# Hybrid attention and SSD layer on eight cores: PSUM operands for three vector steps, one more piece width in the opening, four more raw weight buffers, and a new order of steps

### Which function is being tuned?

```python
def layer(x):                                   # x: (1, 1024, 1024) float32
    h = rms_norm(x, norm_gain)
    q, k, v, z_a, z_s, xbc, dt_raw, gate_pre = split(h @ w_in)
    # branch A: attention over a window of two 64-token chunks, with sinks
    o_a = window_attention(q, k, v, q_gain, k_gain, sinks)
    branch_a = (o_a * silu(z_a)) @ w_attn_proj
    # branch B: Mamba-2 state space mixer
    xbc = silu(causal_conv4(xbc) + conv_b)      # 3072 channels
    xs, bm, cm = split(xbc)                     # 2048, 512, 512
    dt = softplus(dt_raw + dt_bias)
    y = y_diag(cm, bm, dt, xs) + y_off(cm, state) * exp(cumsum(dt * a)) + d_skip * xs
    y_s = rms_norm(y * silu(z_s), ssd_gain)
    branch_b = y_s @ w_ssd_proj
    g_a, g_b = split(sigmoid(gate_pre + b_gate))
    return x + (g_a * branch_a + g_b * branch_b) @ w_out
```

### Which lines change?

- Operands: the two steps of y that formed sums in the SBUF buffer yt now write R in PSUM in place, and the gate is multiplied from PSUM; y's first part waits for a semaphore of its own (y_state_done), behind the first matmul. Attention's output is weighed in place in R and then multiplied by za from PSUM. Merge writes its product back to F in PSUM and adds za from there. Bank 1 of R is released later in y and in attention's output, bank 0 one step later in y.
- Opening: block A1 is computed in two pieces of 512 columns (A1b, A1a), and A0 still in four of 256; A1b stands behind XT5. The step DT stands behind TR0 and four own units, and waits for its banks. There are twelve warm-up matmuls in place of ten, in other places. Of the three opening lists the loads of w1, the weight parts and the norms stand in another order.
- Buffers: four more raw weight buffers, in parts of X that the last own projections have read, used from a unit of the tail on (LATE).
- Order: all lines of STEPS are new, and another set of tail units has its low part on VectorE.

```diff
--- before.py
+++ after.py
@@ -44,6 +44,7 @@
 
 
 TAIL_STAGE, TAIL_SPLIT = 2, NK // 2
+LATE_STAGE = 4
 TAIL_AHEAD = 1
 WARM_UP = (3, 3)
@@ -91,37 +92,37 @@
 
 
 STEPS = """
-W1 XT0 W3 XT1 W1 W1 W1 W1 W2 A0z XT2 XT3 A1z CONV0 XT4 A1y XT5 XT6 A0y A0x XT7 A1x A0w SILU0 CONV1 A1w DT own TR0
-SILU1 own own own DTT C0 C1 C2 KPREP
-A2a C3 CS CST own own TR1 A2b
-A3a CCONV CONV2 own SILU2 own A3b CSILU CSB0 own TR2 own DECMIN0 CONV3 DECEXP0 own own KT
-A4a CONV4 CSB1 A4b own SILU3 ST0 own CB0 own SILU4 TR3 QSQ own QPREP own
-A5a A5b own TR4 own DECMIN1 own CONV5 SILU5 DECMUL0
-A6a ST1 A6b TR5 own own CONV6 LOADGA Y0 own
-A7a QT A7b YT0 CB1 CONV7 own own own SILU6 SC0
-A8a A8b TR6 DECEXP1 CONV8
-A9a SILU7 own own TR7 A9b PT0 own own YSQ0 ST2 CONV9 own DECMUL1 SILU8 PV0
-A10a SILU9 CSB2 TR8 A10b CONV10 TR9 own own own CONV11
-A11a A11b ST3 SILU10 own SILU11 Y1 own
-A12a TR10 A12b CONV12 own own SC1 own SILU12 own
-A13a TR11 A13b TR12
-A14a DECMIN2 PT1 own PV1 YT1 CONV13 YSQ1 own A14b CB2 own own SILU13 OT
-A15a CONV14 ST4 SILU14 DECEXP2 own TR13 A15b CSB3 own TR14 CONV15 own DECMUL2
-A16a ST5 DECMIN3 own Y2 SILU15 A16b DECEXP3 own YT2 own CB3 own CONV16
-A17a TR15 SILU16 A17b CONV17 TR16 DECMUL3 SILU17 own
-A18a A18b TR17 CONV18 YSQ2 own own own SILU18
-A19a CONV19 LOADGB A19b ST6 own TR18 ssd0 ssd0 SILU19 ssd0 own ssd1 TR19 own own own ST7 ssd0 GATEB Y3 ssd0 ssd1 YT3
-ssd0 ssd1 YSQ3 ssd1 RMS MERGE0 ssd0 ssd0 ssd1 ssd1 MT0 MERGE1 ssd1 ssd1 LOADX out0 out1 MT1 out0 out1 out0 out0 out1
+XT0 W1 W1 W2 XT1 W1 W1 W1 CONV0 W3 W1 W1 A0z XT2 XT3 XT4 A0y XT5 SILU0 CONV1 A1b XT6 XT7 A0x A0w
+A1a own own TR0 own own SILU1 DT C0 DTT C1 C2 C3 KPREP
+A2a CS own CST own own TR1 CSB0 A2b KT CONV2 own SILU2 own
+A3a A3b CCONV CSB1 CSILU CONV3 own TR2 DECMIN0 own own DECEXP0 CONV4
+A4a A4b SILU3 own own CB0 ST0 SILU4 QSQ own own QPREP
+A5a A5b TR3 own own own TR4 own CONV5 DECMUL0 SILU5
+A6a LOADGA ST1 A6b TR5 CONV6 own own Y0 DECMIN1 own own
+A7a QT A7b CONV7 own CB1 YT0 SILU6 own
+A8a SC0 A8b TR6 DECEXP1
+A9a CONV8 SILU7 own own YSQ0 TR7 DECMUL1 A9b CONV9 PT0 own own SILU8 ST2 own CSB2 PV0
+A10a SILU9 TR8 A10b CONV10 own SILU10 TR9
+A11a A11b own own ST3 CONV11 own own Y1 SILU11
+A12a A12b TR10 CONV12 own own SC1 own own
+A13a TR11 SILU12 A13b own TR12
+A14a PT1 own PV1 YT1 YSQ1 CONV13 A14b CB2 ST4 CONV14 DECMIN2 own SILU13 OT own
+A15a SILU14 DECEXP2 TR13 own CSB3 A15b own TR14 own
+A16a CONV15 DECMUL2 DECMIN3 ST5 own SILU15 Y2 A16b DECEXP3 YT2 own own own CB3
+A17a CONV16 TR15 SILU16 A17b TR16 CONV17 SILU17 own
+A18a A18b LOADGB TR17 YSQ2 CONV18 own own DECMUL3 own
+A19a SILU18 CONV19 A19b ST6 own SILU19 TR18 ssd0 own ssd0 ssd1 TR19 own ssd0 ssd0 ST7 own own GATEB Y3 ssd1 ssd0 YT3
+YSQ3 ssd0 ssd1 ssd0 RMS MERGE0 LOADX ssd0 ssd1 ssd1 MT0 ssd1 ssd1 MERGE1 ssd1 out0 MT1 out1 out1 out0 out0 out0 out1
 out1
 """
 
 
 
-LOADS_START = "x0 x1 w0 x2 x3 w1 x4 x5 x6 x7 w2"
-
-SCALAR_START = "root0 root1 x0 w0 x1 gain root2 root3 w1 root4 x2 x3 root5 root6 x4 x5 root7 dt x6 x7 w2 w3"
-
-VECTOR_START = "norm0 norm1 x0 x1 norm2 norm3 w1 norm4 x2 x3 norm5 norm6 x4 x5 norm7 x6 x7"
+LOADS_START = "x0 x1 w0 x2 x3 x4 w1 x5 x6 x7 w2"
+
+SCALAR_START = "root0 root1 x0 w0 gain x1 root2 root3 root4 x2 x3 root5 x4 w1 w2 dt root6 root7 x5 x6 x7 w3"
+
+VECTOR_START = "norm0 norm1 x0 x1 norm2 norm3 norm4 x2 x3 norm5 w1 x4 norm6 norm7 x5 x6 x7"
 UNITS_START = SCALAR_START.count("w")
 GAIN_FROM_BANK = 2
 HALF_TILES = 2
@@ -164,14 +165,15 @@
 UNITS = len(UNIT_STEPS)
 UNIT_OF_A = {a: UNIT_OF[LAST_OF_A[a]] for a in range(NA)}
 TAIL = UNIT_OF[("U", "ssd0", 0)]
-
-
-def slots(first, more, since):
-
-
-    last, at, before = [-1] * (first + more), [], []
+LATE = UNIT_OF[("U", "gb", NK // 2 + (LATE_STAGE - 1) // 2)] + SPLIT + STAGE + TAIL_STAGE + 1
+
+
+def slots(first, *later):
+
+
+    last, at, before = [-1] * (first + sum(more for more, _ in later)), [], []
     for w in range(UNITS):
-        n = first + (more if w >= since else 0)
+        n = first + sum(more for more, since in later if w >= since)
         slot = min(range(n), key=lambda i: last[i])
         at.append(slot)
         before.append(last[slot] if last[slot] >= 0 else None)
@@ -179,8 +181,8 @@
     return at, before
 
 
-STAGE_SLOT, STAGE_BEFORE = slots(STAGE, TAIL_STAGE, TAIL)
-SPLIT_SLOT, SPLIT_BEFORE = slots(SPLIT, TAIL_SPLIT, TAIL + SPLIT)
+STAGE_SLOT, STAGE_BEFORE = slots(STAGE, (TAIL_STAGE, TAIL), (LATE_STAGE, LATE))
+SPLIT_SLOT, SPLIT_BEFORE = slots(SPLIT, (TAIL_SPLIT, TAIL + SPLIT))
 
 
 def preparations():
@@ -192,7 +194,8 @@
         upto = min(n + 2, w + ahead + 1, UNITS)
         split[w] = list(range(n, upto))
         n = max(n, upto)
-        upto = min(w + SPLIT + STAGE + 1 + (TAIL_STAGE if w + SPLIT + STAGE >= TAIL else 0), UNITS)
+        ahead = w + SPLIT + STAGE
+        upto = min(ahead + 1 + (TAIL_STAGE if ahead >= TAIL else 0) + (LATE_STAGE if ahead >= LATE else 0), UNITS)
         load[w] = list(range(m, upto))
         m = max(m, upto)
     assert n == m == UNITS
@@ -201,8 +204,8 @@
 
 SPLIT_AT, LOAD_AT = preparations()
 
-VECTOR_UNITS = {5: 0, 6: 0, 8: 2, 9: 6, 10: 6, 11: 6, 12: 6, 14: 9, 15: 9,
-                17: 12, 18: 12, 19: 14, 20: 14, 21: 14, 22: 19, 23: 19, 24: 19, 25: 21}
+VECTOR_UNITS = {4: 0, 5: 1, 8: 4, 9: 5, 10: 7, 11: 7, 12: 8, 14: 9, 15: 9,
+                17: 14, 19: 14, 20: 15, 21: 15, 22: 19, 23: 19, 24: 21, 25: 21, 26: 21, 27: 21}
 
 
 BANK_USE = {"DT": (0, 1), "DTT": (0,), "CS": (1,), "CST": (0,), "TR": (0, 1), "CB": (1,), "QT": (0, 1), "KT": (0,),
@@ -253,6 +256,8 @@
             b, e = CONST_AT[name]
             return cst[:, b + lo:(e if hi is None else b + hi)]
 
+        with nc.sbuf_tensor("sb_late", [P, 2, NK, T], f32) as late:
+            pass
         X = sbuf("X", [P, 2, NK, T], f32r)
         w_stage = sbuf("w_stage", [P, STAGE, 1024])
         w_split = sbuf("w_split", [P, SPLIT, 2, 1024], f32r)
@@ -317,7 +322,7 @@
         q_cos_t, q_sin_t, k_cos_t, k_sin_t = rope[:, 0], rope[:, 1], rope[:, 2:4], rope[:, 4:6]
 
 
-        w_in = sems(*[f"w_in{i}" for i in range(STAGE + TAIL_STAGE)])
+        w_in = sems(*[f"w_in{i}" for i in range(STAGE + TAIL_STAGE + LATE_STAGE)])
         (w_high, w_low_pool, w_low_dve, unit_done) = sems(
             "w_high", "w_low_pool", "w_low_dve", "unit_done")
...
@@ -364,7 +369,21 @@
         def raw_weights(w):
 
             n = STAGE_SLOT[w]
-            return w_stage[:, n, :] if n < STAGE else (flat(kv[:]), ga[:])[n - STAGE]
+            if n < STAGE:
+                return w_stage[:, n, :]
+            n -= STAGE
+            if n < TAIL_STAGE:
+                return (flat(kv[:]), ga[:])[n]
+            n -= TAIL_STAGE
+            return late[:, n % 2, late_part(n), :]
+
+        def late_part(n):
+
+            return NK // 2 + n // 2
+
+        def x_part_read(k):
+
+            return max(UNIT_OF_A[NA - 1], UNIT_OF[("U", "gb", k)]) + 1
 
         def weights(w, part):
@@ -412,8 +431,10 @@
                     wait_rest(sp, STAGE_BEFORE[w])
                 elif STAGE_SLOT[w] == STAGE:
                     sp.wait_ge(pv_done, 2)
-                elif STAGE_SLOT[w] > STAGE:
+                elif STAGE_SLOT[w] == STAGE + 1:
                     sp.wait_ge(own_taken, OWN_GROUPS.index("ap") + 1)
+                elif STAGE_SLOT[w] > STAGE + 1:
+                    sp.wait_ge(unit_done, x_part_read(late_part(STAGE_SLOT[w] - STAGE - TAIL_STAGE)))
                 sp.dma_start(raw_weights(w), a["w_units"][w]).then_inc(w_in[STAGE_SLOT[w]], 16)
 
             for kind, n in words(LOADS_START):
@@ -499,7 +520,7 @@
                 if SPLIT_BEFORE[w] is not None:
                     act.wait_ge(unit_done, SPLIT_BEFORE[w] + 1)
                 elif SPLIT_SLOT[w] >= SPLIT:
-                    act.wait_ge(unit_done, UNIT_OF_A[NA - 1] + 1)
+                    act.wait_ge(unit_done, x_part_read(SPLIT_SLOT[w] - SPLIT))
                 if w == 0:
                     nc.scalar.activation(weights(w, 0)[:, 0:HALF], raw_weights(w)[:, 0:HALF], ACT.Copy).then_inc(w0_half_high, 1)
                     nc.scalar.activation(weights(w, 0)[:, HALF:], raw_weights(w)[:, HALF:], ACT.Copy).then_inc(w_high, 1)
@@ -922,11 +943,11 @@
                     link(nc.vector.tensor_tensor(sums[:, h8], sums[:, h8], sink_e[:, h8], ALU.add))
                     link(nc.vector.reciprocal(inv_sum[:, h8], sums[:, h8]))
                     dve.wait_ge(pv_done, r + 1)
-                    link(nc.vector.tensor_tensor(yt[:].rearrange("p (h d) -> p h d", d=HD), R[:, 1, :].rearrange("p (h d) -> p h d", d=HD),
-                                                 heads(inv_sum[:, h8], HD), ALU.mult))
+                    weighed = R[:, 1, :].rearrange("p (h d) -> p h d", d=HD)
+                    link(nc.vector.tensor_tensor(weighed, weighed, heads(inv_sum[:, h8], HD), ALU.mult))
+                    dve.wait_ge(za_ready, 1)
+                    link(nc.vector.tensor_tensor(to, R[:, 1, :], to, ALU.mult))
                     dve.sem_inc(bank_taken[1], 1)
```

(29 more changed lines are left out.)

### What does the profiler show before the change?

The page is one execution under the profiler, slowest core; times in us unless marked ns, Lnnn a source line. Parts: engine busy times, 40 slices in busy tenths (PEclk is TensorE's granted clock), DMA queues, the critical chain, the costliest instruction groups (busy, mean ns, idle before and its releaser), DMA issues.

```text
span 457.5 us, 6222 instructions; the slowest of 8 cores (450.0 to 457.5 us)
## 1 busy us (share of the span) xinstructions
PE 443.0 (97%) x2395; PEld 371.1 (81%) x2395; DVE 256.9 (56%) x346; ACT 263.7 (58%) x385; POOL 210.8 (46%) x99
## 2 busy tenths in 40 slices
PE   8999999999989989999999999999999999998996
PEld 4899888888778868888888888888888888876786
DVE  3773529742638835536255435454472567288793
ACT  4955774455773551568734627656735846366762
POOL 0207760646668544634705726637263626571304
PEclk9999999999999989999999999999999999998999
DMA  7932941338273425232431523224161433548583
GB/s 217 332 118 74 297 138 47 93 95 185 97 235 136 131 92 183 71 115 78 159 131 47 183 94 135 97 92 147 38 227 49 144 133 139 183 158 282 217 274 127
DMA packets 18655, 66.22 MB, mean 145 GB/s; under 512 B 2081, under 2 KB 2625, under 8 KB 18626
## 3 DMA queue, kind: packets, MB, share of 16 engines
q1 hardware_dynamic: 18432, 65.74, 44.4%
q10 hardware_dynamic: 194, 0.09, 0.1%
HBM read 65.28 MB, written 0.54 MB: 144 GB/s over the span
## 4 chain that ended last, share of the span: by engine, by line
PE 69%; DVE 9%; ACT 8%; DMA 5%; issue 4%; POOL 3%; SPq 0%; DVEq 0%; ACTq 0%
PE F L1029 38%; PE O L1036 13%; PE R L1043 5%; POOL sb_w_split L376 3%; PE R L1147 3%; DVE sb_cv L762 2%; DMA sb_dec<-cs_d 2%; ACT sb_w_split L507 2%; PE O L1131 2%; PE R L1096 2%; PE F L1036 2%; PE R L1156 2%; DMA sb_w_stage<-w_units 1%; DMA sb_ga<-w_units 1%; DVE sb_w_split L376 1%
## 5 line engine op out<-in xcount | busy, mean ns | idle before, releaser
L376 POOL TENSOR_TENSOR sb_w_split<-sb_w_stage,sb_w_split 128x1024 fp32r<-128x1024 f32 (+1 forms) x79 | 188.1, 2395 | 208.8 <-ACT sb_w_split L507 197.7
L1029 PE MATMUL F<-sb_X,sb_w_split 128*128 128x512 f32 (+1 forms) x1056 | 226.9, 372 | 0.3 <-POOL sb_w_split L376 0.2
L1029 PEld LDWEIGHTS F<-sb_X,sb_w_split 128*128 128x128 f32 x1056 | 184.2, 188 | 34.5 <-POOL sb_w_split L376 1.1
L507 ACT ACTIVATE sb_w_split<-sb_w_stage 128x1024 fp32r<-128x1024 f32 x84 | 88.0, 1057 | 70.0 <-PE F L1029 42.9
L762 DVE SCALAR_TENSOR_TENSOR sb_cv<-F,sb_cst,sb_cv 128x1023 f32<-128x1023 f32 (+2 forms) x60 | 76.9, 1282 | 62.2 <-ACT sb_cv L581 60.0
L1036 PE MATMUL O<-sb_w_split,sb_X 128*128 128x512 f32 x318 | 80.0, 400 | 0.6 <-ACTq L690 0.6
L1036 PEld LDWEIGHTS O<-sb_w_split,sb_X 128*128 128x128 f32 x318 | 58.9, 191 | 12.6 <-issue 1.2
L859 DVE TENSOR_TENSOR R<-R,sb_ddt 128x512 f32<-128x512 f32 (+1 forms) x32 | 18.5, 625 | 31.2 <-PE R L1043 31.2
L609 ACT ACTIVATE sb_xd<-R 128x512 fp32r<-128x512 f32 (+1 forms) x32 | 16.9, 540 | 25.7 <-DVE R L859 22.4
L581 ACT ACTIVATE sb_cv<-F,sb_cst 128x1024 f32<-128x1024 f32 x20 | 22.2, 1109 | 14.2 <-PE F L1029 14.2
L867 DVE TENSOR_TENSOR sb_xd<-R,sb_xd 128x512 fp32r<-128x512 f32 (+1 forms) x32 | 20.0, 624 | 12.8 <-ACT sb_xd L609 8.7
(11 more groups left out here) (220 smaller groups left out, 454.6 us busy)
## 6 DMA issues: line engine op xcount, KB each, us to landing
sb_w_stage<-w_units SPq DMA_DIRECT2D x92, 512.0 KB, 4.1
sb_kv<-w_units SPq DMA_DIRECT2D x6, 512.0 KB, 4.8
sb_ga<-w_units SPq DMA_DIRECT2D x6, 512.0 KB, 5.1
sb_early<-x SPq DMA_DIRECT2D x4, 512.0 KB, 8.5
sb_dec<-cs_d SPq DMA_DIRECT2D x4, 512.0 KB, 6.4
sb_cv<-x SPq DMA_DIRECT2D x3, 512.0 KB, 12.4
sb_dec<-x SPq DMA_DIRECT2D x2, 512.0 KB, 14.2
sb_early<-c_w SPq DMA_DIRECT2D x2, 512.0 KB, 6.3
```

The source lines that it names most:

```text
L376: return eng.tensor_tensor(weights(w, 1)[:, at], raw_weights(w)[:, at], weights(w, 0)[:, at].bitcast(f32), ALU.subtract)
L507: nc.scalar.activation(weights(w, 0), raw_weights(w), ACT.Copy).then_inc(w_high, 1)
L1029: last = nc.tensor.matmul(bank, weights(w, wp)[:, k * P:(k + 1) * P], X[:, xp, k, tokens], start=(k == 0 and wp == 0 and xp == 0), stop=(k ...
```

### What were the times without the change?

| | |
|---|---|
| median of 3 runs | 461.72 us (460.01 to 463.03) |
| the profiled execution's own time | 459.28 us |
| its span on the slowest core (core 7) | 457.5 us |
| spans of the eight cores | 450.0 to 457.5 us |
| TensorE (PE) busy | 443.0 us, 97% of the span |
| ScalarE (ACT) / VectorE (DVE) / GpSimd (POOL) busy | 263.7 / 256.9 / 210.8 us |
| granted TensorE clock, mean of the cores | 0.993 to 1.000 |
| DMA | 66.22 MB, 145 GB/s on the mean |
| chain that ended last, share of the span | PE 69%, DVE 9%, ACT 8%, DMA 5%, POOL 3% |

### What happened to the run time?

New time over old: 0.9939, so faster.

| | before | changed | ratio, 95% interval |
|---|---|---|---|
| first comparison, 21 runs each | 463.03 us | 460.88 us (456.55 to 463.21) | 0.9939 (0.991 to 0.9968) |
| later comparison, 11 and 7 runs, the same two kernels | 460.44 us | 452.16 us | 0.984 (0.9807 to 0.9873) |

A forecast was written before the change was run, and what follows sets the result against it. The prediction took TensorE to bound the kernel, busy for 443.0 of 457.5 us. Its terms, +1.5 - 3.5 - 2 = -4 us, gave 457.7 us from 461.72 us, with a range of 452 to 465 us.

The forecast's parts named there:

- the opening: Block A1 in two halves saves about 0.6 us, but TensorE stands some 2 us longer there: net 1.5 us lost.
- the middle: Decay rows' load, issued a row of steps earlier, is hidden: 2.5 us won, perhaps 1 us more from other reorderings.
- the tail: Kernel's end: earlier weight loads by four more raw buffers, shorter waits for state product and last transposed merge: 2 us won.
- the operands: Steps of y with a PSUM operand cost about the same; y begins earlier but bank 1 is held longer: 0.
- The way to a slower kernel: In-order engines block at new places, 1 us in some eight of twenty blocks: about 467 us; slower by over 1%: 0.17.

### Why was the prediction right in its direction, and where its sum was wrong?

The prediction was 457.7 us, 4 us or 0.9% less than before: 1.5 us lost in the opening, 3.5 us won in the middle, 2 us in the tail, nothing by the operands. Measured were 460.88 us against 463.03 us, a ratio of 0.9939 (0.991 to 0.9968).

**Main cause.** The kernel is faster because TensorE stands less in the middle and in the tail. Between 100 and 165 us it stood 0 to 4.2 us on the eight cores, and now less than 0.2 us; from 380 us on it stood 3.7 to 4.7 us, and now 0.5 to 3.1 us. Where all cores had a high clock the ratio was 0.984, which is 1.6% or 7.4 us, and two parts share it. With opening and middle put back the ratio was 0.9915, so that they are worth 0.75% or 3.4 us; with the whole tail put back it was 0.9945, so that it is worth 1.05% or 4.8 us. These are differences of ratios from different comparisons, each ratio with an interval of about 0.33% to either side, so that each part is known to some 2 us.

**The middle: right, and right in size.** It was to win 3.5 us because the load of the decay rows, issued earlier, would be hidden. The load was issued 14 us earlier (at 91.82 against 105.57 us on the slowest cores), VectorE's wait for it fell from 3.2 to 7.2 us on the eight cores to nothing, and putting middle and opening back cost 3.4 us. With the opening alone put back the ratio was 0.9829, and no core waited for the load, so by these runs the cost is the middle's. What the prediction did not see is how this counts: the wait reaches TensorE in full on no core, and differently on each. The core whose VectorE waited 3.2 us lost nothing between 100 and 165 us, the one with 7.2 us lost 4.2 us. As the slowest core sets the time, it is the longest of these losses that was won. The rotation of the queries (two steps of 3.30 us beside GpSimd, 1.23 us after the reordering) was not in the prediction either. Neither the load nor the rotation was tried by itself, so how they share the 3.4 us is open.

**The tail: right in direction, mis-sized.** Its term was 2 us, and it measured 4.8 us by the ratios. The profiled executions say 3.2 us: from the end of the last block A (the last of the twenty products over all tokens) to the end of a core it took 60.3 us on the mean of the eight cores before, 57.1 us in the changed kernel, and 60.3 us with the tail put back. Of this, 2.2 us are less standing of TensorE from 380 us on, about what was counted. Part of the rest is the clock, to which the prediction gave nothing: a wait of 2.0 to 2.1 us ahead of the last state product stood on all eight cores, and behind it that product took 4.2 to 4.3 us on four of them, 3.74 us on a fifth and 2.8 us on three; in the changed kernel the wait is gone, and the product takes 2.7 us on all.

The prediction also took these waits and part of a load as separate small gains. The runs showed that order and buffers work only together. With the new order and without the four late raw weight buffers the kernel took 458.2 us, a ratio of 0.9989 to the kernel before, as weight loads of 7 to 9 us stood in the chain of waits that ended last. With the late buffers and the tail's old order it took 461.92 us, a ratio of 1.0039: GpSimd's subtractions, brought forward by the early loads, ran beside VectorE's splits ahead of the merge's last low part, and these took 2.2 us each in place of 1.2 us. With neither the ratio was 0.9945, with both 0.984. Nor was the 2.1 us wait had alone: when one split was moved in the kernel before, that wait fell to between 0 and 1.25 us, a wait for the gated y behind it grew from 0.3 us to between 1.0 and 2.4 us, and the time (ratio 0.9984, 0.9949 to 1.0019) didn't change measurably.

**The opening: seen rightly, not worth what it was given.** TensorE was to stand some 2 us where a quarter of block A1 had filled the time, for 1.5 us lost. It stood 1.4 to 1.6 us there, and the step behind block A1 began 1.25 us later (at 45.15 against 43.90 us on core 2, in the first comparison). But with the old opening put back the ratio was 0.9829 (0.978 to 0.9879) against 0.984, which can't be told apart. In the profiled executions the old opening brought seven cores to the end of the last block A at 389.8 to 390.9 us, against 390.0 to 393.0 us with the new one, but the eighth stood 3.3 us between 100 and 165 us and got there at 394.4 us. So a lead was there, and a wait on one core took it back; whether the old opening brings that wait about is open.

**The operands: right.** They were put at 0, and with the old operands the kernel took 452.49 us, a ratio of 0.9858 (0.98 to 0.9916).

**The way to a slower kernel: it did not come.** The prediction feared 1 us of new wait in some eight blocks, and put that at 467 us; that counts the opening's loss twice, as 457.7 us and 8 us are 465.7 us. Between 165 and 380 us TensorE stood 0.1 us on each core of the changed kernel, 0.2 us before. Outside the opening, the one wait that grew by more than some tenths is that for the last gated y, 0 to 2.5 us in place of 0.3 us.

**The clock: a term that was missing.** In the first comparison cores 6 and 7 ran at a mean granted clock of 0.95 to 0.98, and one of them was the slowest in every run. The change won 0.6% there (2.8 us) and 1.6% in the later comparison (7.4 us), so some 4.6 us were not seen in the first. That is read from two comparisons and was not made by an experiment, and what lowers the clock of these cores is open. The changed code alone doesn't do it, as the same code ran at 0.99 to 1.0 elsewhere; that it does so where the first comparison was made isn't excluded, as in the profiled execution of the kernel before all cores had 0.993 to 1.000. A plausible reading is that a slower clock uses up waits, of which the kernel before has more: in the first comparison TensorE stood 0.0 us from 380 us on on the changed kernel's cores 6 and 7, and 0.5 to 2.5 us on the other six. It is argued and not shown.

The sum of -4 us thus came near what was measured (-2.2 us by the medians, -2.8 us by the ratio) by luck in part: two misses stood against each other, a tail sized too small, and no clock. With a high clock on all cores the gain was 7.4 us, nearly twice the sum.

### What carries over to other kernels?

Where several cores run the same program and the slowest counts, read a stretch on all cores before pricing it: a wait that is 0 on one core and 4 us on another is worth its longest. More buffers and the order of the steps that fill them are one change: here, with the new middle in place, each half without the other was no better than the kernel before (1.0039 and 0.9989), neither half gave 0.9945, and both gave 0.984. Before a wait is counted as won, look up what would hold the engine next: of the 2.1 us here, most came back at the next wait when one split alone was moved.

### What did the runs show of the hardware that was not expected?

- A VectorE step with both inputs in SBUF is stretched beside a GpSimd subtraction, and one with an input in PSUM is not. In the kernel before, on core 3, the product for attention's output took 2.14 us beside a GpSimd subtraction that ran from 298.37 to 300.77 us, and the step from PSUM ahead of it 0.69 us. In the changed kernel, of the first comparison, four such steps with an input in PSUM took 0.69 to 0.70 us each, while GpSimd was busy for the whole stretch (in the windows the columns are: length, then busy time of PE, PEld, DVE, ACT and POOL):

```profile
298.34 0.69 DVE L925 TENSOR_TENSOR sb_yt<-R,sb_stat 128x512 f32<-128x512 f32 x1 [3.96 <-PE R L1195]
299.18 2.14 DVE L929 TENSOR_TENSOR sb_za<-sb_za,sb_yt 128x512 f32<-128x512 f32 x1
```

```profile
166.99:169.98 2.99, 2.99 (x15) 2.46 (x14) 2.77 (x5) 1.06 (x1) 2.99 (x2) 1.00 0.70 188
```

  The Trainium skill's page "SBUF — State Buffer", in its section "Who interferes with whom", says that a VectorE instruction with two SBUF inputs contends with a GpSimd instruction that reads SBUF, and that one with at most one SBUF input does not, outside the modes in which it uses two ports. The traces agree, with 2.14 us against 0.69 us. So the new operands do remove a stretch, but of the twelve such steps of y, output and merge on that core of the kernel before only this one was hit, and with the old operands put back the time was the same.
- A wait of 2.0 to 2.1 us can cost TensorE more than itself, and need not. Behind such a wait for the last state product in the kernel before, the granted clock was 0.60 on the mean over the next 4.25 us on core 2, and the product took 4.27 us in place of 2.68: the wait of 2.06 us cost 3.65 us. So it was on four of the eight cores, and in part on a fifth (3.74 us). On the other three the clock stayed at 1.00 behind a wait of the same length, and the product took 2.8 us. What decides between them isn't shown.
- On core 7, in the first comparison, the granted clock was 0.88 over a stretch of 15 us, on the mean between the two levels of 1.2 and 2.4 GHz, although TensorE was busy throughout and had been before. A block of 48 matmuls took 12.66 us there, and 11.05 us on core 3 of the same execution. The two stretches on core 7:

```profile
339.00:354.00 15.00, 15.00 (x82) 1.00 0.15 54
...
360.00:375.00 15.00, 15.00 (x70) 0.88 0.53 176
```
